# Half-loaded key slab, ScalarE high parts by block, and context values between two modulation slabs

## What was changed

The key slab is loaded by two DMAs of four feature blocks each, the first with a semaphore of its own; the first high part waits for that semaphore. The high parts of the tokens' first four blocks move from one VectorE copy to four ScalarE copies, and TensorE waits for them block by block. TensorE computes the first half of the context's keys for tile 0, and one block of four of tile 1, between the rows of modulation slabs 1 and 3; two more blocks after the columns, the last after the gate ranks.

```diff
@@ sync
-                if (name, s) == ("mod", MODS[-1]):
+                if (name, s) == ("w_in", 2):
+                    v, src = view(n, KT, 512), slab_source(name, s)
+                    sp.dma_start(v[:, 0:4, :], src[:, 0:4, :]).then_inc(keys_half_in, 16)
+                    sp.dma_start(v[:, 4:, :], src[:, 4:, :]).then_inc(landed[SLOT_OF[n]], 16)
+                elif (name, s) == ("mod", MODS[-1]):
@@ scalar, pre_hi(i)
-                act.wait_ge(landed[SLOT_OF[n]], 16 * NTH[n])
+                if i == 0:
+                    act.wait_ge(keys_half_in, 16)
+                else:
+                    act.wait_ge(landed[SLOT_OF[n]], 16 * NTH[n])
@@ scalar
             pre_hi(0)
+            for kt in range(4):
+                act.wait_ge(G["h_ready"], kt + 1)
+                act.activation(hhi[:, kt, :], x_mod[:, kt, :], ACT.Copy).then_inc(G["hhi_ready"], 1)
             c_affine(0)
@@ vector, x_lo(q)
-                dve.wait_ge(G["hhi_ready"], q + 1)
+                dve.wait_ge(G["hhi_ready"], q + 4)
@@ vector
-                if q == 0:
-                    dve.tensor_copy(hhi[:, v, :], x_mod[:, v, :]).then_inc(G["hhi_ready"], 1)
                 x_lo(q)
@@ tensor, keys_x
                     for k in range(KT // 2):
                         kt = KT // 2 * u + k
+                        if u == 0 and p_ == 0:
+                            pe.wait_ge(G["hhi_ready"], kt + 1)
@@ tensor
-            def t_pre(o, i, hi, lo, tt):
+            def t_pre(o, i, hi, lo, tt, blocks=range(KT // 2)):
-                for k in range(KT // 2):
+                for k in blocks:
@@ tensor
-            for s in MODS[2:]:
-                mod_rows(s)
+            mod_rows(MODS[2])
+            pe.wait_ge(G["clo_ready"], 1)
+            t_pre(kc_bank(0), 0, chi, clo, 0)
+            t_pre(kc_bank(1), 0, chi, clo, 1, (0,))
+            mod_rows(MODS[3])
             for s in MODS[2:]:
                 mod_cols(s)
-            pe.wait_ge(G["clo_ready"], 1)
-            t_pre(kc_bank(0), 0, chi, clo, 0)
+            t_pre(kc_bank(1), 0, chi, clo, 1, (1, 2))
             pe.wait_ge(lr_in, 16 * 9)
@@ tensor
-            t_pre(kc_bank(1), 0, chi, clo, 1).then_inc(G["pre_used"], 1)
+            t_pre(kc_bank(1), 0, chi, clo, 1, (3,)).then_inc(G["pre_used"], 1)
             gates_of(0)
```

More of the change, by code:

```diff
@@ L441, in build @@
         ident_in = sem("identity_in")
+        keys_half_in = sem("first_half_of_key_slab_in")
         mod_half_in = sem("first_half_of_last_early_modulation_slab_in")
```

## What the kernel has to compute

```python
# _adaln: six rows of 1024 for c (tokens) and for c_ctx (context)
sh1, sc1, g1, sh2, sc2, g2 = split(silu(c) @ w_mod + b_mod, 6)
csh1, csc1, ... = split(silu(c_ctx) @ w_mod + b_mod, 6)

hc = rmsnorm(ctx, norm1_g) * (1 + csc1) + csh1
hx = rmsnorm(x, norm1_g) * (1 + sc1) + sh1
# _project, of both: p = h @ w_in, split into u, q, k, v, g, gates, lr
#   k is columns 512..1024 of u, q, k, ... (slab 2 of w_in); lr the last 32 columns
#   la = log_sigmoid(lr @ a2 + ab) / 16
st_f, st_b = final_states(kc, vc, lfc), final_states(flipped)     # from the context
ox = gla_bidirectional(qx, kx, vx, lfx, lbx, st_f, st_b)
x = x + g1 * mixer_out(...)          # then 32 experts in groups, then two attention layers
```

## The kernel as it stood

| | |
|---|---|
| median of three timed runs | 1369.92 us |
| lowest and highest | 1368.49, 1371.04 us |
| span of the profiled execution | 1365.8 us |
| TensorE busy in the span | 1195.7 us (88%) |
| DMA, mean over the span | 272 GB/s |
| chain that ended last | PE 68%, DMA 24%, DVE 3%, ACT 2% |

### Profiler output for the unedited kernel

How to read it: one execution, slowest core, us unless ns; L and a number is a source line. 1 busy time by engine, 2 the same in 40 slices (tenths; PEclk the granted TensorE clock), 3 DMA queues, 4 the chain that set the end, 5 groups by cost and what they waited for, 6 DMA issues and landing times.

```text
span 1365.8 us, 22197 instructions
## 1 busy us (share of the span) xinstructions
PE 1195.7 (88%) x9435; PEld 923.8 (68%) x9435; DVE 651.7 (48%) x991; ACT 485.2 (36%) x695; POOL 0.2 (0%) x4
## 2 busy tenths in 40 slices
PE   5999999999867665766666799999999999999997
PEld 4677788887434333333333599878888799888886
DVE  4445446786111010210201467576666767766665
ACT  5552246554101000000000346454444456554443
POOL 0000000000000000000000000000000000000000
PEclk9999999999998878988998999999999999999999
DMA  9757666579999999999999972436364444554520
GB/s 342 258 194 249 229 231 245 196 279 380 428 419 428 429 429 425 428 429 428 428 428 428 391 256 99 150 123 246 133 238 150 176 155 155 185 204 166 223 86 31
DMA packets 89116, 371.95 MB, mean 272 GB/s; under 512 B 6491, under 2 KB 8329, under 8 KB 76365
## 3 DMA queue, kind: packets, MB, share of 16 engines
q1 hardware_dynamic: 87480, 369.73, 69.0%
q10 hardware_dynamic: 1556, 1.08, 0.3%
HBM read 369.74 MB, written 1.05 MB: 271 GB/s over the span
## 4 chain that ended last, share of the span: by engine, by line
PE 68%; DMA 24%; DVE 3%; ACT 2%; issue 1%; SPq 1%; ACTq 0%; DVEq 0%
DMA arena<-in_moe_w 20%; PE ring L2034 8%; PE ring L2478 7%; PE ring L2023 5%; PE acc L2126 4%; PE acc L2127 4%; PE acc L2128 4%; PE ring L2036 4%; PE ring L2025 2%; DMA arena<-in_w_mod 2%; PE acc L2007 2%; PE acc L2009 1%; PE acc L2008 1%; DMA arena<-in_moba_w_qkv 1%; PE ring L2172 1%
## 5 line engine op out<-in xcount | busy, mean ns | idle before, releaser
L2478 PE MATMUL ring<-arena 128*32 128x256 f32 x2048 | 152.2, 463 | 76.2 <-DMA arena<-in_moe_w 76.2
L2478 PEld LDWEIGHTS ring<-arena 128*32 128x32 f32 x2048 | 79.5, 132 | 144.5 <-issue 72.8
L1280 DVE TENSOR_TENSOR wlo<-arena,whi 128x2048 fp32r<-128x2048 f32 x56 | 128.0, 2290 | 50.6 <-ACT whi L839 50.6
L1704 DVE TENSOR_TENSOR arena<-arena,ring 128x128 f32<-128x128 f32 x32 | 12.2, 380 | 258.7 <-ACT arena L1084 258.7
L1084 ACT ACTIVATE arena<-ring 128x128 f32<-128x128 f32 x32 | 8.9, 277 | 349.2 <-PE ring L2478 349.2
L839 ACT ACTIVATE whi<-arena 128x2048 fp32r<-128x2048 f32 x56 | 106.8, 1910 | 43.7 <-PE acc L2128 25.4
L2034 PE MATMUL ring<-xboth,whi 128*128 128x512 f32 x320 | 113.8, 398 | 0.0
L2036 PE MATMUL ring<-xboth,wlo 128*128 128x256 f32 x320 | 89.8, 281 | 0.0
L2497 PE MATMUL ring<-arena 128*32 128x256 f32 x1024 | 62.1, 382 | 29.7 <-DVE arena L1707 27.7
L2497 PEld LDWEIGHTS ring<-arena 128*32 128x32 f32 x1024 | 31.7, 109 | 58.1 <-DVE arena L1707 31.8
L2034 PEld LDWEIGHTS ring<-xboth,whi 128*128 128x128 f32 x320 | 60.1, 188 | 14.6
(11 more groups left out here) (418 smaller groups left out, 2654.8 us busy)
## 6 DMA issues: line engine op xcount, KB each, us to landing
arena<-in_moe_w SPq DMA_DIRECT2D x94, 2048.0 KB, 21.1
arena<-in_mlp_w_in SPq DMA_DIRECT2D x16, 2048.0 KB, 10.3
arena<-in_mlp_w_out SPq DMA_DIRECT2D x16, 2048.0 KB, 7.8
arena<-in_w_mod SPq DMA_DIRECT2D x11, 2048.0 KB, 8.3
arena<-in_w_in SPq DMA_DIRECT2D x11, 2048.0 KB, 9.3
arena<-in_moba_w_qkv SPq DMA_DIRECT2D x6, 2048.0 KB, 19.5
arena<-in_dil_w_qkv SPq DMA_DIRECT2D x4, 2048.0 KB, 8.9
arena<-in_w_gla_br SPq DMA_DIRECT2D x2, 2048.0 KB, 7.9
```

What stands on the lines that cost most here:

```text
L1280: dve.tensor_tensor(lo, raw, hi.bitcast(F32), ALU.subtract).then_inc(G["split_ready"], 1)
L2478: ins = pe.matmul(o, xs[:, kt, j, :], w[kt][g], start=(kt == 0), stop=(kt == KT - 1))
```

## On the chip

New time over old: 0.9981, so close to no change.

Timed 17 times each, side by side, the kernel after took 1365.81 us (median; 1364.64 to 1367.36) and the kernel before 1368.49 us (1366.67 to 1371.05). The ratio is 0.9981, with a 95% interval of 0.9974 to 0.9988: 2.6 us faster, 1.6 to 3.6. More runs of before lowered its median from the 1369.92 us of the first three. Two things can be read from the times alone: the gain is larger than the 1.5 us forecast, and the runs of the kernel after lie within 2.7 us of each other, those of before within 4.4 us.

A forecast was written before the change was run, and what follows sets the result against it. The prediction took the DMA stream until 39.52 us, then TensorE, as bounds: 1.5 us gained of 3.5 moved, with gates at 50.3 instead of 51.84, gave 1369.9 - 1.5 = 1368.4 us, range 1366.4 to 1370.3 eight times in ten.

The forecast's parts named there:

- the 1.5 us forecast: At the gates: start at 50.3 instead of 51.84 us, 1.5 us gained of 3.5 moved.
- Slab 3's landing does not move: Last early modulation slab: lets TensorE go on at 39.52 us as before, since the bytes ahead stay the same.
- The keys gain about 1.2 us; rows of slab 1 from about 34.2: Ahead of the landing: the keys' last pass starts near 32.1 instead of 33.26 and ends near 34.2 us.
- Fifteen context products end at 39.7, just as the landing comes: After rows of slab 1 end at 36.1: fifteen context matmuls take 3.5 to 3.7 us, ending at 39.7.
- Columns about 0.9 us later, gates held by VectorE at 50.3: Behind the landing: slab 3's first half delays columns 0.9 us; VectorE ends context's rest at 49.4, two copies put gates at 50.3.
- TensorE's saving ahead of the gates: Between gate ranks and gates: 2.94 us less context work for TensorE, the time of twelve context matmuls.
- The gain should last to the end: From the gates to the kernel's end: everything to the experts follows TensorE's progress, so the 1.5 us gain stays.
- Two things bound the kernel there, the DMA stream and TensorE itself: Where the change acts: the DMA stream bounds until slab 3 lets TensorE go on at 39.52 us, then TensorE.
- 1369.9 - 1.5: Whole kernel: time before of 1369.9 us less the 1.5 us gained at the gates, giving 1368.4 us.
- The strongest way to the other side, both halves landing together: Key slab: both halves land at 27.36, rests 2.3 us back, gates near 52.6, 1370.7 us; chance of slower 0.10.

The follow-up runs named there:

- the run with the delay: Nine idle TensorE products of 512 columns added ahead of the rows of modulation slab 4, against the kernel after; 1373.75 us, ratio 1.0029 to before.

## Looking back

### Why the prediction missed the size of the gain

The main cause of the measured 2.6 us is that the change fills a wait of TensorE with work that was due later. That paid in two ways, and the prediction had one. First, moving 3.5 us of context products (those of the context's keys) into TensorE's wait for the last early modulation slab, slab 3, starts TensorE's products of the gates, the next work behind this stage, 1.6 to 1.7 us earlier (at 50.15 us; before, at 51.77 by the timeline and 51.84 by the chain of waits), and the shift lasts: the expert slabs are issued 1.6 us earlier. Second, the same filling ends a wait of about 1.5 us (1.47 us of idle TensorE in the first trace of before) behind which TensorE sometimes falls to its lower clock. The kernel before, traced a second time, was granted 0.50 from 42.4 to 46 us and lost 3.2 us there; in all five traces in which the wait was filled, the clock there was 1.00. With that wait filled by idle products (whose results nobody uses) and nothing moved, the kernel was 1.4 us faster (0.1 to 2.6). Added up, 1.6 and 1.4 make 3.0 us, inside the measured 1.6 to 3.6.

Step by step:

- *Slab 3's landing does not move.* Right: TensorE starts its rows at 39.55 us after, and the second half of them at 39.52 before. Where TensorE waited for the same loads as after, with the context products put back, it was 39.42.
- *The keys gain about 1.2 us; rows of slab 1 from about 34.2.* Right: 34.08, against 35.27 before. VectorE's rest of the weights was the limit (29.62 against 29.80), as said.
- *Fifteen context products end at 39.7, just as the landing comes.* Right: slab 3's rows follow them at 39.55 without a wait.
- *Columns about 0.9 us later, gates held by VectorE at 50.3.* Right: columns at 41.41 against 40.52, gates at 50.15 behind 0.84 us of waiting for VectorE. Of 3.5 us moved, 1.6 to 1.7 were gained. One term on the way was too small: TensorE's saving ahead of the gates was put at 2.94 us, that of twelve products, where fifteen were moved (35.93 to 39.55 us after). It did no harm, because VectorE and not TensorE set the start of the gates.
- *The gain should last to the end.* Right as far as it can be measured: 7.73 us of idle products added at 64 us made the kernel 6.6 to 7.4 us longer.
- *Two things bound the kernel there, the DMA stream and TensorE itself.* This step failed. TensorE was not a constant: its clock was left out. The wait at slab 3 was taken for 1.47 us of lost time and no more, and the one profile of before, which showed a granted clock of 1.00 around it, was of an execution in which the clock did not fall. The term left out is worth 1.4 us on average, as the run with the filled wait measured it (0.1 to 2.6).
- *1369.9 - 1.5.* The base was the median of three runs; 17 runs of the same kernel gave 1368.49. From there the same sum gives 1367.0 us. So 1365.81 lies under the range of 1366.4 to 1370.3 by 0.6 us, and of the 2.6 us between forecast and time 1.4 are due to the base. The other 1.2 are gain that the forecast lacked, which the clock's 1.4 can account for.
- *The strongest way to the other side, both halves landing together.* It did not happen, since the first high part started at 24.65. Made to happen, by letting ScalarE wait for the whole slab, it put the gates at 52.48, where 52.6 was forecast; but the time was that of before (ratio 0.9999), not 0.8 us more. The clock kept by the filled wait, 1.4 us, can account for the difference; the interval, from 1.6 us faster to 1.4 slower, does not prove it.

The other runs fit the two parts. With the context products moved alone the gates came only 0.3 us earlier, yet the kernel was 1.9 us faster (0.7 to 3.0); 0.3 and 1.4 make 1.7. With the half slab and the ScalarE copies but the products put back, TensorE was idle twice, the clock fell to 0.56 from 42.4 to 46 us, the gates came 1.5 us later and the kernel was not faster (ratio 1.0010).

Still open: in how many executions of the kernel before the clock falls. Two traces, one with and one without, do not tell; as an estimate, the average of 1.4 us over a loss of 3.2 would make it four in ten, but the loss need not be the same each time, and the 1.4 has an interval of 0.1 to 2.6. A rival for part of the gain is open too. The clock also falls in some executions just ahead of the experts, near 326 us, and the one trace of the kernel after does not show it there; whether the change makes that rarer was not tried. In a pair of traces with the same head, one with this second fall (idle products in the wait) and one without (before), the spans were 1366.2 and 1365.8 us, so there it cost 0.4 us at most. With the context products put back its price looks higher: the expert slabs near 291 us were issued 1.8 us later than before, and the span ended 3.6 us later. Nor does the filled wait alone make the times narrower: with ScalarE waiting for the whole slab, they scattered over 6.1 us, more than the 4.4 of before.

### What to carry to other kernels

A wait of TensorE can be worth more than its length where the clock falls behind it: fill it with work that is due anyway, or try idle products of the same length. Read the granted clock from more than one trace before calling it full, and take the base of a forecast from more than three runs when the effect is 0.1 or 0.2%. When work is moved out of an engine's stream, look for what stands next in line. Here the first half of slab 3's rows, once done inside the wait, came behind the landing (0.9 us), and VectorE's copies then held the gates (0.84 us): together half of what was moved.

### What the runs showed of the hardware that was not expected

The same program, in two executions, was granted TensorE's full clock (1.00, products of 0.23 us) or the lower level (0.50, products of 0.43 us) in the same stretch, behind idle times of 1.47 and 1.33 us that differ by 0.14 us. The Trainium skill ("TensorE: Matmul & The Clock Gate", Part 1) says that the gate's window is free-running and does not reset when a kernel starts, so that one kernel shows other numbers of slow products at its start from run to run. In these two traces the number differs in the same way in the middle of a kernel, with none and some ten context products at 0.43 us.

The length of the wait does not decide alone. With ScalarE waiting for the whole slab, TensorE was idle for 2.03 us ahead of the first key products, at 29.94 us, and the granted clock behind it was 1.00.

The clock falls in a second place, just ahead of the experts. There the eight products with the identity that open the accumulators (line 2381 before) took 3.68 us in the first trace of before and 5.38 in the second, where the granted clock was 0.76 from 326 to 330 us; the profiles of four of the five other experiments had it too. So it comes with the change (in the run with the delay) and without it, and can add to the scatter of both. From 330 to 760 us, among the experts, every trace has 0.83 to 0.93. Neither was studied further.
